# Routing without GpSimd's share and without copies, scores between value tiles, operand waits by tile, and a new order of exponentials and gates

**Trace summary.** One profiled execution on the slowest core, in us unless ns is written; L12 is line 12 of the kernel. 1 busy time (PEld: TensorE's weight loads), 2 busy tenths in 40 slices (PEclk: granted clock), 3 DMA queues, 4 the chain that ended last, 5 costly groups with the idle time before them and its releaser, 6 DMA issues.

```text
span 1714.3 us, 25265 instructions
## 1 busy us (share of the span) xinstructions
PE 1549.9 (90%) x9869; PEld 1032.3 (60%) x9870; DVE 832.3 (49%) x1246; ACT 426.5 (25%) x837; POOL 590.1 (34%) x450
## 2 busy tenths in 40 slices
PE   4999996999999898889989989893999999999991
PEld 2688543678788785555778758672555544444441
DVE  2898404453446684447846954517333333323334
ACT  2432103443001123641300110024222222222222
POOL 2333204124643323336464454616122222222222
PEclk9999998999999998889989989996999999999996
DMA  9212512001221213319123312514999999999984
GB/s 328 99 49 99 148 49 86 13 1 50 98 99 50 100 50 148 128 69 338 64 89 131 140 38 92 218 44 129 377 430 429 429 429 429 428 429 429 429 362 155
DMA packets 66941, 329.95 MB, mean 192 GB/s; under 512 B 3868, under 2 KB 4236, under 8 KB 53824
## 3 DMA queue, kind: packets, MB, share of 16 engines
q1 hardware_dynamic: 58896, 294.66, 43.6%
q0 software_dynamic: 7568, 34.32, 5.8%
q10 hardware_dynamic: 416, 0.14, 0.0%
HBM read 311.98 MB, written 17.13 MB: 192 GB/s over the span
## 4 chain that ended last, share of the span: by engine, by line
PE 51%; issue 24%; DVE 9%; POOL 9%; DMA 4%; ACT 3%; SPq 1%; POOLq 0%; DVEq 0%; ACTq 0%
PE bank L899 33%; PE bank L943 5%; POOL arena L776 5%; PE bank L975 3%; PE bank L1047 3%; DMA arena<-in_w_ada_dram 2%; PE bank L962 2%; DVE arena L1972 1%; ACT arena L1457 1%; POOL y_scr L779 1%; PE bank L1069 1%; POOL ring_low L573 1%; DMA arena<-in_w_in_dram 1%; SPq L525 1%; PE bank L809 1%
## 5 line engine op out<-in xcount | busy, mean ns | idle before, releaser
L573 POOL TENSOR_TENSOR ring_low<-arena,w_high 128x1024 fp32r<-128x1024 f32 x104 | 263.8, 2541 | 381.9 <-DVE w_high L1583 363.1
L1239 PE MATMUL bank<-arena 128*64 128x512 f32 x1056 | 234.1, 593 | 7.1 <-DMA arena<-in_w_exp_up_dram 6.0
L899 PE MATMUL bank<-hT_low,w_high 128*128 128x512 f32 x576 | 225.8, 392 | 0.0
L1583 DVE CAST w_high<-arena 128x1024 fp32r<-128x1024 f32 x100 | 88.1, 889 | 187.9 <-PE bank L899 127.1
L1239 PEld LDWEIGHTS bank<-arena 128*64 128x64 f32 x1056 | 75.1, 137 | 160.0 <-issue 144.9
L899 PE MATMUL bank<-h_high,w_high 128*128 128x512 f32 x384 | 151.8, 395 | 0.6 <-DVE arena L1804 0.6
L899 PE MATMUL bank<-h_high,ring_low 128*128 128x512 f32 x384 | 150.3, 391 | 0.0
L1696 DVE SCALAR_TENSOR_TENSOR arena<-arena,vec 128x512 f32<-128x512 f32 (+1 forms) x156 | 133.5, 856 | 5.5
L1217 PEld LDWEIGHTS bank<-arena 128*128 128x128 bf16 x3264 | 104.3, 100 | 41.6 <-issue 41.6
L776 POOL TENSOR_TENSOR arena<-arena 64x1024 f32<-64x1024 f32 x33 | 77.7, 2355 | 139.4 <-DVE arena L2127 139.4
L899 PEld LDWEIGHTS bank<-hT_low,w_high 128*128 128x128 f32 x576 | 109.3, 190 | 22.1 <-issue 0.2
(11 more groups left out here) (406 smaller groups left out, 2717.8 us busy)
## 6 DMA issues: line engine op xcount, KB each, us to landing
arena<-in_w_exp_gate_dram SPq DMA_DIRECT2D x32, 2048.0 KB, 17.1
arena<-in_w_exp_up_dram SPq DMA_DIRECT2D x32, 2048.0 KB, 19.9
arena<-in_w_exp_down_dram SPq DMA_DIRECT2D x32, 2048.0 KB, 18.1
arena<-in_w_in_dram SPq DMA_DIRECT2D x22, 2048.0 KB, 7.8
arena<-in_w_ada_dram SPq DMA_DIRECT2D x12, 2048.0 KB, 9.0
y_scr<-arena POOLq DMA_DIRECT2D x49, 256.0 KB, 7.9
arena<-in_w_branch_dram SPq DMA_DIRECT2D x6, 2048.0 KB, 7.9
arena<-a_scr POOLq DMA_DIRECT2D x4, 2048.0 KB, 9.3
```

The source lines that it names most:

```text
L573: g.tensor_tensor(raw_tile(u, ring_low), raw_tile(u), hi_slot(u).bitcast(f32), ALU.subtract).then_inc(w_lo, 1)
L899: ins = mm(bk(gi)[:, 0:n_tok], a[:, k, :], b, start=k + j == 0, stop=(k, j) == (KT - 1, 2))
L1239: ins = mm(bank[1 + j][at:at + BS, :], xg[:, k, :], w[:, k, :], start=k < 2, stop=k >= KT - 2)
L1583: v.tensor_copy(hi_slot(u), raw_tile(u)).then_inc(w_hi, 1)
```

**Timings so far.**

| what | before |
|---|---|
| time, median of 3 | 1714.0 us (1713.04 to 1716.18) |
| profiled execution, its own time | 1715.92 us |
| its span | 1714.3 us |
| busy: PE, DVE, POOL, ACT | 1549.9, 832.3, 590.1, 426.5 us |
| mean granted clock of PE | 0.953 |
| last `wo` product issued at | 1150.6 us |
| first `gather` product, first expert product | 1191.5, 1197.9 us |
| last product of the loop ends | 1678.6 us |
| HBM traffic from 1230 to 1660 us | about 429 GB/s |

**Reference program.**

```python
def token_mixer(hc, hl, ...):
    uc, ul = hc @ w_in, hl @ w_in                 # one projection, 11,312 columns
    # pooling mixer: window means minus self per group of 256 channels, then pool_w
    # mLSTM: 4 heads of 256; scores q.k, times exp(decay), times v, forward and backward
    # Mamba-2: 16 heads of 64, decay exp(acs_t - acs_s), gate silu(z), forward and backward
    # out = (sum over branches of sigmoid(mg_b) * (branch_b @ w_branch_b)) @ w_out

def hier_moe(h, w_rg, b_rg, w_re, b_re, w_gate, w_up, w_down):
    t = h.reshape(n_tok, d)                       # h = rmsnorm(x) * (1 + scale) + shift
    lg = (t @ w_rg) + b_rg                        # 4 groups
    _, grp = lax.top_k(lg, 1)
    p_grp = softmax(lg)[grp]
    le = ((t @ w_re) + b_re).reshape(n_tok, 4, 8)[grp]
    top_v, top_i = lax.top_k(le, 2)               # two of eight experts of the group
    weight = p_grp * softmax(top_v)
    # tokens sorted by expert and padded to blocks, then per block
    a = silu(xblk @ w_gate[e]) * (xblk @ w_up[e])
    y = a @ w_down[e]                             # summed back into the tokens by weight
```

**Modification.** It does seven things. The scores of head 0 are computed between value tiles 9 and 10, with their copies and the exponentials of direction 0, and POOL's fetch of the running maxima waits for value tile 9 and no longer for 11. The first tile of an operand waits for its low parts one contraction step at a time. In the Mamba-2 stage gate tile 4 moves from chunk 1 to chunk 2, and ACT computes the exponentials of chunk 1 ahead of the silu of gate tiles 0 to 3. The first two `mg0` tiles stand between `pw` tiles 3 and 4. In routing the copies of the stream in token order are gone (the final sum reads them from PSUM, transposed after the loop), the shift is left out of the split parts and added to the gathered tokens in the loop by DVE in place of ACT's copy, and the rest of the split's first step is taken by DVE straight from PSUM in place of two POOL steps. The counts of earlier chunks are summed by PE. A square-root table is asked for earlier.

```diff
-Z_AT = ((0, 1, 2, 3), (4,), (5, 6), (7,))
+Z_AT = ((0, 1, 2, 3), (), (4, 5, 6), (7,))
+SILU_AT = ((), (0, 1, 2, 3), (4, 5, 6), (7,))
...
+        if name == "v":
+            items += [("v", i, "A") for i in range(10)] + [("S", i, "A") for i in range(NC_ALL)]
+            items += [("v", i, "A") for i in range(10, 12)] + [("S", i, "A") for i in range(NC_ALL, HEADS * NC_ALL)]
+            continue
+        if name == "pw":
+            items += [("pw", i, "A") for i in range(4)] + [("mg0", i, "A") for i in range(2)]
+            items += [("pw", i, "A") for i in range(4, 8)] + [("mg0", i, "A") for i in range(2, 8)]
...
 # POOL
-            pool.wait_ge(gemm_done, place[("v", 11)] + 1)
+            pool.wait_ge(gemm_done, place[("v", 9)] + 1)
...
+            pool.wait_ge(ada2_read, 1)
+            pool.dma_start(sh_scr.rearrange("(k p) -> p k", p=P), ada[:, 24:32, 0], allow_slow_non_contiguous=True).then_inc(sh_out, 16)
             low_weights("wo", 3, 8)
+            pool.wait_ge(sh_out, 16)
+            pool.dma_start(shift_pk, sh_scr.rearrange("(p k) -> p k", k=KT)).then_inc(sh_in, 16)
...
-            for q in range(8 + 1):
-                if q < 8:
-                    add_shift(q)
-                if q >= 1:
-                    i, half = (q - 1) % 4, (q - 1) // 4
-                    pool.wait_ge(split_hi, q)
-                    g.tensor_tensor(by_row(h2tok, i, half), by_row(h2tok, i, half), by_row(parts[0], i, half), ALU.subtract
-                                    ).then_inc(split_lo, 1)
-            for q in range(Q_POOL):
+            for q in range(8):
...
 # PE
+                    if low_from is not None:
+                        pe.wait_ge(op_lo, low_from + k + 1)
...
             for m in range(12):
+                if m == 10:
+                    score(0)
...
-            pe.wait_ge(op_lo, 48)
             for m in range(KT):
-                tile_w3("wo", m, merged_high, merged_low)
+                tile_w3("wo", m, merged_high, merged_low, low_from=40 if m == 0 else None)
...
-                    for k in range(KT):
-                        ins = mm(bank[6 + k // 4][:, P * (k % 4):P * (k % 4) + P], shift_col[:, k, :], ident[:, :],
-                                 start=True, stop=True)
...
-            for q in range(4):
-                to_tokens("xtok", q, xl)
             last_of(route(KT - 1), route_mm)
-            for q in range(4, 6):
-                to_tokens("xtok", q, xl)
...
+            pe.wait_ge(loop_end, 1)
+            for q in range(8):
+                i, half = q // 2, q % 2
+                for m in range(4):
+                    ins = tr(bank[q][:, P * m:P * m + P], xl[:, 4 * half + m, P * i:P * i + P], ident[:, :])
+                last_of(ins, xl_tr)
...
 # ACT
+            for m in range(12):
+                if m == 10:
+                    copy_scores(0)
+                    exps(0, 0)
...
+            A(em[:, :, :], em[:, :, :], ACT.Exp, scale=-1.0).then_inc(em_ok, 1)
+            act.wait_ge(ssd_pre, 1)
+            A(e_in[:, :, :, :], acs[:, :, :, :], ACT.Exp).then_inc(ssd_exp, 1)
...
-                for m in Z_AT[i]:
+                for m in SILU_AT[i]:
                     silu_z(m)
...
+                if m == 0:
+                    A(ms[:, 12:13], eps[:, :], ACT.Sqrt)
...
-            for q in range(8 + 3):
+            for q in range(8 + 2):
                 if q < 8:
-                    A(by_row(h2tok, i, half).rearrange("p b f -> p f b"), src[:, :].rearrange("p (f b) -> p f b", b=KT),
-                      ACT.Copy, scale=ms[:, 8 + i:9 + i]).then_inc(act_read, 1)
+                    A(by_row(parts[0], i, half).rearrange("p b f -> p f b"), src[:, :].rearrange("p (f b) -> p f b", b=KT),
+                      ACT.Copy, scale=ms[:, 8 + i:9 + i]).then_inc(split_hi, 1)
...
-                        for half in range(2):
-                            take_gathered(blk + 1, half)
...
 # DVE
-            for q in range(8):
-                i, half = q % 4, q // 4
-                src = got("xtok", q)
-                v.tensor_copy(xltok[:, i, 512 * half:512 * half + 512], src[:, :]).then_inc(dve_read, 1)
...
+            def rest_of(q):
+
+                i, half = q % 4, q // 4
+                dve.wait_ge(split_hi, q + 1)
+                v.scalar_tensor_tensor(by_row(h2tok, i, half).rearrange("p b f -> p f b"),
+                                       bk(place[("htok", q)])[:, :].rearrange("p (f b) -> p f b", b=KT), ms[:, 8 + i:9 + i],
+                                       by_row(parts[0], i, half).rearrange("p b f -> p f b"), ALU.mult, ALU.subtract
+                                       ).then_inc(dve_read, 1)
+
             first_max(ghot, gmax, lg, 4)
+            rest_of(0)
...
-            v.tensor_copy(mtot, b7[:, P:2 * P].rearrange("p (i e) -> p i e", i=NC_LAT))
-            link(v.tensor_copy(ptmp, b7[:, 0:P].rearrange("p (i e) -> p i e", i=NC_LAT)))
-            for i in range(1, NC_LAT):
-                v.tensor_tensor(ptmp[:, i, :], ptmp[:, i, :], mtot[:, i - 1, :], ALU.add)
-                link(v.tensor_tensor(mtot[:, i, :], mtot[:, i, :], mtot[:, i - 1, :], ALU.add))
...
+            def take_gathered(n, half):
+
+                dve.wait_ge(gather_mm, n * 2 + (half + 1))
+                v.tensor_tensor(xg[:, 4 * half:4 * half + 4, :], bank[(0, 5)[half]][:, 0:4 * BS].rearrange("p (k s) -> p k s", s=BS),
+                                shift_pk[:, 4 * half:4 * half + 4, None].to_broadcast([P, 4, BS]), ALU.add).then_inc(xg_ok, 1)
...
+                        take_gathered(blk + 1, 0)
                         dve.wait_ge(a_tr, blk + 1)
...
+                        take_gathered(blk + 1, 1)
                         dve.wait_ge(gather_mm, blk * 2 + 4)
...
-                link(v.scalar_tensor_tensor(a, a, wtok[0][:, i:i + 1], xltok[:, i, :], ALU.mult, ALU.add))
+                    ins = v.scalar_tensor_tensor(a[:, at], a[:, at], wtok[0][:, i:i + 1], bank[2 * i + half][:, :], ALU.mult, ALU.add)
```

More of the change, by code:

```diff
@@ L99, in build @@
     for name, n, e in stages:
-        if name in ("BTr", "xTr", "mg2"):
+        if name in ("BTr", "xTr", "mg2", "xtok", "htok"):
+            continue
+        if name == "wo":
+            items += [("wo", i, "V") for i in range(8)] + [("htok", i, "V") for i in range(8)]
             continue
@@ L885, in _, with tile_w3 @@
             last_of(ins, gates_mm)
-            def tile_w3(name, m, high, low, idx=None, n_tok=T, ready=None):
+            def tile_w3(name, m, high, low, idx=None, n_tok=T, ready=None, low_from=None):
                 u, gi = unit_no[(name, m)], place[(name, m if idx is None else idx)]
@@ L931, in _, with score @@
                     last_of(ins, brow_tr)
+            def score(h):
+                for cc in range(NC_ALL):
+                    gi = place[("S", NC_ALL * h + cc)]
+                    freed(pe, gi)
+                    if cc == 0:
+                        pe.wait_ge(silu_done, 24)
+                    for j in range(2):
+                        ins = mm(bk(gi)[:, :], kT[:, 2 * h + j, P * cc:P * cc + P], qT[:, 2 * h + j, :],
+                                 start=j == 0, stop=j == 1)
+                    last_of(ins, gemm_done)
             for m in range(12):
+                if m == 10:
+                    score(0)
                 half, cc = m // NC_ALL, (m + NC_CTX) % NC_ALL
@@ L952, in _ @@
                     last_of(ins, mback_tr)
[L955 to L964, removed]
             def weigh(h, d):
@@ L1153, in _ @@
                 last_of(ins, gemm_done)
-            for m in range(KT):
[L1155 to L1158, removed]
-            pe.wait_ge(op_lo, 48)
+                if m == 3:
+                    for n in range(2):
+                        tile_w3("mg0", n, h_high2, hT_low)
+            for m in range(2, KT):
+                tile_w3("mg0", m, h_high2, hT_low)
+            for m in range(KT):
+                tile_w3("wb0", m, br0_high, br0_low, low_from=32 if m == 0 else None)
             def route(m):
@@ L1164, in route, with to_tokens @@
                 return mm(bank[4][64:P, :], ones[:, 0:64], sq2[:, m, :], start=m == 0, stop=m == KT - 1)
+            def to_tokens(name, q, src):
+                i, half = q % 4, q // 4
+                gi = place[(name, q)]
+                freed(pe, gi)
+                for m in range(4):
+                    ins = tr(bk(gi)[:, P * m:P * m + P], src[:, 4 * half + m, P * i:P * i + P], ident[:, :])
+                last_of(ins, gemm_done)
             for m in range(KT):
[L1167 removed]
+                tile_w3("wo", m, merged_high, merged_low, low_from=40 if m == 0 else None)
                 if m == 2:
@@ L1175, in _ @@
                     for k in range(KT):
-                        mm(bank[5][:, 0:WIDE], shift_col[:, k, :], w_route[:, k, :], start=k == 0, stop=k == KT - 1)
-                    for k in range(KT):
-                        ins = mm(bank[6 + k // 4][:, P * (k % 4):P * (k % 4) + P], shift_col[:, k, :], ident[:, :],
```

(53 more changed lines are left out.)

97 lines of the change are left out of this document (48 added, 49 removed).

**Forecast.** TensorE was taken to bound the kernel up to the expert loop, whose length its products and weight stream fix. Gains of 8 + 0 + 6 + 7 + 11 = 32 us gave 1682 us, range 1674 to 1693 us.

**Effect.** New time over old: 0.9886, so faster.

| | before | changed |
|---|---|---|
| time, median | 1715.09 us (4 runs) | 1695.93 us (4 runs, 1695.01 to 1698.94) |
| ratio to before | | 0.9886, 95% interval 0.9874 to 0.9899 |
| profiled execution, its own time / span | 1715.92 / 1714.3 us | 1695.01 / 1693.4 us |
| busy: PE, DVE, POOL, ACT | 1549.9, 832.3, 590.1, 426.5 us | 1552.6, 851.5, 576.0, 401.4 us |

The change is 19.2 us faster by the medians and 20.9 us by the two profiled executions. 1682 us was predicted, in a range from 1674 to 1693 us: the direction held, the size did not.

The account below looks back on a forecast made before the run.

Parts of the forecast that it names:

- Attention: The 12.5 us wait on POOL's fetch of maxima, starting two value tiles earlier: about 5 us stay, 8 us won.
- What bounds the kernel: TensorE up to the expert loop, then the loop's products and weight stream; closing TensorE's waits ahead only starts the loop earlier.
- Mamba-2 gates: TensorE's two waits of 4.8 us: nothing won, since chunk 3's exponentials still start only after gate tile 6's silu.
- Pooling: Two `mg0` tiles fill the 8.3 us wait and keep the clock, 10 us; `mg0` tile 4's low weights cost 4: 6 us.
- Output projection: About 5 us of the 5.5 us wait go and the dropped shift products give 2: 7 us won.
- Routing: Copies gone and early table load 3 us, position sums' tail 5, small operations partly relieved: loop about 11 us earlier.
- the tail of position sums: In routing, the tail of position sums among the small operations is gone: 5 us.
- The way to end slower that was feared most: Expert loop: DVE's two additions per block delay TensorE's operands, 1.2 us in 33 blocks, 40 us: 1722 us; slower, chance 0.03.

**Why the prediction was right in direction and 13 us off in size.**

The change took 19.2 us off (1715.09 to 1695.93 us by the medians, ratio 0.9886), where 32 us were forecast: 1682 us, in a range from 1674 to 1693. The main cause of the gain is that TensorE's waits ahead of the expert loop shrank and the loop starts 21.3 us earlier, with its own length kept (480.7 us before, 480.9 after). Attention gave 7.6 us of this, pooling 6.5, routing 6.4. The main cause of the missing part lies in two terms of the sum, the output projection and routing, which were forecast at 7 and 11 us and came to 1.7 and 6.4 us (6.9 with the first gathered tile).

- **What bounds the kernel.** It was said that only waits of TensorE ahead of the loop pay and the loop merely moves. That held: the lead at the loop's first product, 21.3 us, is still 21.1 us at its last and 20.9 us at the end. The transposes moved behind the loop cost nothing: they run under the fetch of rows.
- **Attention, 8 us forecast, 7.6 measured, for a reason that was wrong.** The forecast gave it to POOL's fetch of maxima starting two value tiles earlier. Putting scores, exponentials and fetch back cost nothing (ratio 0.9885 against 0.9886). The number came out by luck. The gain is that of one line, four casts on DVE moved ahead of a wait: POOL's subtractions of 10.4 us had stood behind those casts and ahead of the fetch. That line alone in the old kernel gave a ratio of 0.9948 and shortened the stage from 75.6 to 68.6 us (68.1 in the changed kernel). The other half of the forecast's reason was right: DVE's first weights stand behind ACT's small exponentials and about 5 us of wait stay (4.9). With these exponentials moved ahead, the wait was 0.7 us, the first weighted product came 4.3 us earlier, the clock did not fall, and the stage became 7.0 us shorter.
- **Mamba-2 gates, 0 forecast, 0 measured.** The mechanism held as put: the second chunk comes earlier, the displaced gate tile runs behind it, and the last chunk's exponentials still wait for the silu of gate tile 6. With the old order put back the ratio is the same to four places and the stage takes 85.0 against 85.2 us.
- **Pooling, 6 us forecast, 6.5 measured in the pair of profiles.** Both halves were there: the wait of 8.3 us and its slow clock closed, and a new wait of 4.2 us opened for POOL, which subtracts eight operand tiles ahead of the weights of `mg0` tile 4. That the size agrees is luck in part, since the forecast took one execution's wait for the kernel's. A transfer whose landing swings between 8.9 and 13.5 us sets it. With the old order put back, in the changed kernel, the wait was 3.9 us in the traced execution and the stage only 2.4 us longer than the changed one; the old kernel with nothing but the four casts moved had the wait of 3.9 us too. Over four executions the old order cost about 5 us by the ratios, in two pairs of times some 7 us apart; which landing each had is not shown.
- **Output projection, 7 us forecast, 1.7 measured: the step that failed.** The forecast counted the waits that close and put at nothing what TensorE would meet by arriving earlier. The operand's wait closed as forecast, 5.5 to 0.6 us and a lead 5.3 us larger, and the dropped shift products gave 1.8. But TensorE then reached the first routing products 18 us earlier than before, and the DMA of their bias had been started only 11 us earlier, behind POOL's work; it landed 9.7 us later, while the first experts' weights kept the DMA engines busy. TensorE waited 3.8 us, its granted clock was 0.80 in the 8 us around this wait, and the lead fell from 18.0 to 12.9 us. With these products one tile later the wait was gone, the stretch up to the expert loop 5.5 us shorter (ratio 0.9846), and the output projection, from `mg0` tile 4 to the last `wo` tile, 7.6 us shorter than before the change, close to the 7 forecast.
- **Routing, 11 us forecast, 6.4 measured: the other term.** Its sum was 3 us for the copies and the table load, 5 for the tail of position sums, the rest for smaller operations. The copies went and the table load came early: the chain of small operations starts 4.9 us behind the last `wo` tile in place of 7.6, near the 3 us forecast. DVE's small comparisons fell from 1.19 to 0.19 us where POOL was idle. But the forecast named no new cost for ACT's first step of the split, which took 1.12 us a tile in the old kernel. It writes bf16 now, single elements 128 apart, and takes 2.56 us; the eight tiles took 21.6 us and held the table of blocks until 1164 us. Written in rows of 64 the same step takes 0.67 us and the stage, from the last `wo` tile to the first gather product, is 4.5 us shorter (ratio 0.9858): 40.6 us before, 34.2 changed, 29.7 with the rows, so 10.9 us gained where 11 were forecast. The forecast also gave the moved position sums no cost on TensorE. They take 6.2 us there in place of 1.2, and with the rows they are what the table waits for. Which of routing's other edits brought how much was read from the traces alone; none was taken back by itself.
- **The 1.3 us by which the lead shrinks behind attention** are not the change's. From the end of the `o`-tile transposes to Mamba-2's first small products it took 228.6 us before (436.67 to 665.25) and 229.8 us changed (429.40 to 659.24), and 227.7 to 230.0 us in experiments that leave this stretch as the change has it. The difference goes with the clock behind the transposes: the changed kernel's was granted 0.66 from 429 to 434 us, the old kernel's 1.00. With the later routing products, whose code is the same up to there, it was 1.00 and the stretch took 228.5 us; the old kernel with only the casts moved had the slow clock (0.62 from 430.5 to 435 us) and 229.8 us. What decides it is open.
- **The way to end slower that was feared most**, DVE's two additions in a block lengthening the loop by 1.2 us in each of 33 blocks, did not happen. They take 0.42 us each and fall between DVE's other steps, and the loop keeps its length.

With both cures, the routing products one tile later and the high part in rows, the kernel took 1685.1 us, ratio 0.9827. What the forecast left out is thus recovered for the larger part, about 10 of 13 us. By the Trainium skill, *ScalarE: Activation LUTs*, section "What ACT_TABLE_LOAD costs", such an ACTIVATE runs at one element a cycle for float32 and bf16 alike, some 0.7 us for 512 elements as an estimate from its figures; that agrees with the 0.67 us in rows and not with the 2.56 us scattered, and the measurement decides.

The shrinking of DVE's comparisons agrees with the Trainium skill, *SBUF — State Buffer*, section "Who interferes with whom": a two-input operation of VectorE with both inputs in SBUF contends with GpSimd's reads, a reduction does not. In the old kernel's routing the comparisons took up to 1.19 us beside POOL's operations while the reductions among them stayed at 0.19 us.

**What to carry to other kernels.**

Follow a wait back through every engine's own order, not only to the operation that released it: the fetch on which attention hung was late because of four casts that another engine had queued behind an unrelated wait. When TensorE is to arrive earlier, list what it meets next with its own clock, such as transfers started by a busy engine, and ask whether they too come earlier. And price an operation whose output type or order of elements changes, or that moves to another engine, as a new one.

**What the runs showed of the hardware.**

- ACT's copy of 128x512 from PSUM took 0.67 us when it wrote bf16 in rows of 64 elements and read PSUM eight elements apart, 1.12 us when it read in order and wrote float32 elements 128 apart, and 2.56 us when it did the same with bf16. The slow case is bound to scattered 2-byte writes; by which mechanism no run here shows.
- In the changed kernel's routing ACT's contiguous copy to bf16 took 0.94 us directly behind a scattered one, whose record still ran when it began, and 0.63 us elsewhere.
- At a granted clock of 0.50, 28 products of 32 columns took 6.2 us (0.22 us each) and four of 128 columns 1.2 us (0.31 us each): a quarter of the columns saved less than a third of the time.
- A transfer of 2 MB of weights beside three started by POOL landed after 13.5 us in one execution and 8.9 us in another, in two kernels with the same order of work in that stage.
- A wait of 4.9 us was followed by a stretch at a mean granted clock of 0.71, part of it at 1.2 GHz (0.50 from 280.4 to 285 us) and part at 2.4 GHz; with a wait of 0.7 us in its place the clock stayed at 1.00, which is 2.4 GHz. The stage became 7.0 us shorter, not 4.3.
